# A two-layer diffusion backbone on 8 cores: rows scaled and squared one tile at a time, one group's queries cast on ScalarE, all filler work laid out again, the last two row tiles finished in halves

## The edit

`S` and `Y` become units of one tile each, and every list of PROGRAM is laid anew with them. Each `Y` unit has a number for its engine; all lists give 0, VectorE, so the ScalarE form is not used. In the opening, the first square of K0[2] moves ahead of query 3, its other three are spread behind it, and the four of K0[3] and the unit QC of row tile 3 move into the first attention stage. For group S0[0] alone ScalarE also casts the queries. The last two row tiles (LAST) are squared in two halves, the first as soon as its half is there; VectorE adds the two sums and EPS, GpSimd does only the pow; the scale and the store are done in halves. The six attention lists are laid anew in the same manner and are cut here.

```diff
+QUERIES_ON_SCALAR = (S0[0],)
...
-    (None, [("MA", 0, 0, 0), ("S", K0[0]), ("MA", 0, 0, 1), ("MA", 0, 1, 0), ("MA", 0, 1, 1), ("Y", K0[0]), ("MA", 0, 2, 0), ("MT", 0, 0),
-        ("MT", 0, 1), ("MA", 0, 2, 1), ("N", K0[0], 2), ("WQ", 0), ("MA", 0, 3, 0), ("MT", 0, 2), ("MA", 0, 3, 1), ("N", K0[0], 0), ("MT", 0, 3),
-        ("N", K0[0], 1), ("N", K0[0], 3), ("RM", K0[0]), ("S", K0[1]), ("Y", K0[1]), ("KV", K0[0], 0), ("KV", K0[0], 1), ("KX", K0[0]),
-        ("N", K0[1], 0), ("N", K0[1], 1), ("N", K0[1], 2), ("N", K0[1], 3), ("KX", K0[1]), ("KC", K0[0]), ("RM", K0[1]), ("KV", K0[1], 0),
-        ("KV", K0[1], 1), ("KT", K0[0]), ("Q", S0[0], 0), ("KC", K0[1]), ("RM", S0[0]), ("QC", S0[0], 0), ("Z", S0[0], 0), ("Q", S0[0], 1),
-        ("KT", K0[1]), ("Z", S0[0], 1), ("Q", S0[0], 2), ("QC", S0[0], 1), ("RL", K0[3]), ("XE", K0[0]), ("QT", S0[0], 0), ("WF", 0),
-        ("Q", S0[0], 3), ("Z", S0[0], 2), ("QT", S0[0], 1), ("S", K0[2]), ("QC", S0[0], 2), ("S", K0[3]), ("RL", S0[1]), ("QC", S0[0], 3),
-        ("Z", S0[0], 3)]),
-    (S0[0], [("RM", K0[3]), ("XE", K0[1]), ("QT", S0[0], 2), ("QT", S0[0], 3), ("Y", K0[2]), ("XE", K0[2]), ("N", K0[2], 3), ("N", K0[2], 2),
+    (None, [("S", K0[0], 0), ("S", K0[0], 1), ("MA", 0, 0, 0), ("MA", 0, 0, 1), ("S", K0[0], 2), ("S", K0[0], 3), ("Y", K0[0], 0, 0),
+        ("MA", 0, 1, 0), ("MA", 0, 1, 1), ("Y", K0[0], 1, 0), ("Y", K0[0], 2, 0), ("Y", K0[0], 3, 0), ("MA", 0, 2, 0), ("MT", 0, 0),
+        ("MT", 0, 1), ("N", K0[0], 2), ("WQ", 0), ("MA", 0, 2, 1), ("MA", 0, 3, 0), ("MT", 0, 2), ("MA", 0, 3, 1), ("N", K0[0], 0), ("MT", 0, 3),
+        ("RM", K0[0]), ("S", K0[1], 0), ("S", K0[1], 1), ("N", K0[0], 3), ("S", K0[1], 2), ("N", K0[0], 1), ("S", K0[1], 3), ("Y", K0[1], 0, 0),
+        ("Y", K0[1], 1, 0), ("Y", K0[1], 2, 0), ("Y", K0[1], 3, 0), ("KV", K0[0], 0), ("KX", K0[0]), ("KV", K0[0], 1), ("N", K0[1], 1),
+        ("N", K0[1], 0), ("N", K0[1], 2), ("N", K0[1], 3), ("KC", K0[0]), ("RM", K0[1]), ("KX", K0[1]), ("KV", K0[1], 0), ("KV", K0[1], 1),
+        ("Q", S0[0], 0), ("RM", S0[0]), ("KC", K0[1]), ("KT", K0[0]), ("QC", S0[0], 0), ("Q", S0[0], 1), ("Z", S0[0], 0), ("Q", S0[0], 2),
+        ("RL", K0[3]), ("QC", S0[0], 1), ("KT", K0[1]), ("Z", S0[0], 1), ("QT", S0[0], 0), ("WF", 0), ("S", K0[2], 0), ("Q", S0[0], 3),
+        ("Z", S0[0], 2), ("QT", S0[0], 1), ("XE", K0[0]), ("S", K0[2], 1), ("QC", S0[0], 2), ("Z", S0[0], 3), ("S", K0[2], 2), ("S", K0[2], 3)]),
+    (S0[0], [("Y", K0[2], 0, 0), ("S", K0[3], 0), ("S", K0[3], 1), ("S", K0[3], 2), ("RL", S0[1]), ("S", K0[3], 3), ("QC", S0[0], 3),
+        ("QT", S0[0], 2), ("XE", K0[1]), ("Y", K0[2], 1, 0), ("RM", K0[3]), ("QT", S0[0], 3), ("Y", K0[2], 2, 0), ("Y", K0[2], 3, 0),
+        ("XE", K0[2]), ("N", K0[2], 3), ("N", K0[2], 2), ("N", K0[2], 1), ("N", K0[2], 0), ("Y", K0[3], 0, 0), ("Y", K0[3], 1, 0),
+        ("Y", K0[3], 2, 0), ("idle", 4), ("Y", K0[3], 3, 0), ("KV", K0[2], 0), ("KV", K0[2], 1), ("N", K0[3], 3), ("N", K0[3], 0), ("XE", K0[3]),
...
@@ -385,6 +394,7 @@
 NORMS = {t: [u[2] for u in uses(("N",)) if u[1] == t] for t in [P0, P1] + K0 + K1 + S0[1:]}
 BEGUN = [u[1:] for u in uses(("OA",))]
 TURNED = [u[1] for u in uses(("NT",))]
+LAST = [(S1[1], 2), (S1[1], 3)]
 FINALS = [u[1:] for u in uses(("F",))]
 STATS = [(u[1], i) for u in uses(("S",)) for i in (u[2:] or range(4))]
 WHOLE = [u[1] for u in uses(("KX",))]
@@ -459,7 +469,7 @@
         scs = T("scs", [128, 16], F32)
         mdc = T("mdc", [128, 2, 24, 2], F32)
         gsc_s = T("gsc_s", [128, 2, 2, 8], F32)
-        ms = T("ms", [128, 36], F32)
+        ms = T("ms", [128, 38], F32)
         rstd = T("rstd", [128, 36], F32)
         half = T("half", [128, 8], F32)
         ss = T("ss", [128, 2, 8], F32)
@@ -565,6 +575,21 @@
             return cst[:, c:c + 1]
 
 
+        def rows_scaled(t):
+
+            tiles = [u[2:] for u in uses(("Y",)) if u[1] == t]
+            return [(who, t, [i for i, by in tiles if by == n][-1]) for n, who in enumerate(("dve_yb", "act_yb")) if any(by == n for _, by in tiles)]
+
+        def rows_wait(t, i, by):
+
+            first = [u[2:] for u in uses(("Y",)) if u[1] == t and u[3] == by][0] == (i, by)
+            src = ("K",) + t[1:] if t[0] == "S" else t
+            return (r1_free("Y", t) if first else []) + ([("pool_rstd", t, i)] if t == TILED else [("pool_rstd", src)] + xready(t) if first else [])
+
+        def queries_cast(t, i):
+
+            return ("act_kb" if t in QUERIES_ON_SCALAR else "dve_kb", t, "q", i)
+
         def norm_ends(t):
 
             return [("act_xn", t, [kp for kp in NORMS[t] if kp % 2 == 0][-1]), ("dve_xn", t, [kp for kp in NORMS[t] if kp % 2][-1])]
@@ -578,8 +603,9 @@
             read = [("acc", s, "kv", 1) if s[0] == "K" else ("acc", s, "b1")]
             return read + [("pool_xe", own_xn(s))] * (own_xn(s)[0] == "K")
 
+        NORM_FIRST = {t: [u[2] for u in uses(("N",)) if u[1] == t][0] for t in [u[1] for u in uses(("N",))]}
         R1_ORDER = [(u[0] if u[0] in ("Y", "Z") else "F", u[1]) for u in uses(("Y", "Z", "f"))
-                    if u[0] == "Y" or (u[0] == "Z" and u[2] == 0) or u[2:] == ("zp1",)]
+                    if (u[0] == "Y" and u[1:] == [v[1:] for v in uses(("Y",)) if v[1] == u[1]][0]) or (u[0] == "Z" and u[2] == 0) or u[2:] == ("zp1",)]
 
         def r1_free(kind, t):
             i = R1_ORDER.index((kind, t))
@@ -702,7 +728,9 @@
                 yield
 
             def normed(t, kp):
-                e.wait_ge(*at("dve_yb", t, 3))
+                if kp == NORM_FIRST[t]:
+                    for ev in rows_scaled(t):
+                        e.wait_ge(*at(*ev))
                 b = take((t, "n", kp), ("dve_xn" if kp % 2 else "act_xn", t, kp))
                 for kk in range(2):
                     for i in range(4):
@@ -767,7 +795,7 @@
                     xn_in(t)
                 if i == 0 and t in (S0[0], S1[0]):
                     e.wait_ge(*at("d_wiQ", t[1]))
-                b = take((t, "q", i), ("dve_kb", t, "q", i))
+                b = take((t, "q", i), queries_cast(t, i))
                 for k in range(8):
                     mm = first(e.matmul(banks[b], lhsT=xn_of(t)[:, k, i * 128:(i + 1) * 128], rhs=wi[:, k, QO:QO + 512],
                                   start=(k == 0), stop=(k == 7)))
@@ -1076,6 +1104,12 @@
                 e.activation(out=aside(i, ("act_ms", t, i)), in_=rows_of(t, i), func=AF.Square, scale=1.0 / 32.0,
                              accum_out=m[:, i:i + 1]).then_inc(*up("act_ms", t, i))
 
+            def norm_rows(t, i, by):
+                if by == 0:
+                    return
+                wait(*rows_wait(t, i, 1))
+                e.activation(out=ybf[:, i, :], in_=rows_of(t, i), func=AF.Identity, scale=cols_of(t)[1][:, i:i + 1]).then_inc(*up("act_yb", t, i))
+
             def normed(t, kp):
                 l, v = t[1], int(t[0] == "P")
                 if kp % 2:
@@ -1098,7 +1132,7 @@
                     if t == P1:
                         wait(("pv", BASE[S0[2]] - 1))
                     if t == K1[0]:
-                        wait(("dve_yb", K1[0], 3))
+                        wait(*rows_scaled(K1[0]))
                 e.activation(out=qset[s][0][:, i2 * 256:(i2 + 1) * 256].rearrange("p (i c) -> p i c", i=2), in_=bv[:, :, 0:128],
                              func=AF.Square).then_inc(*up("act_sq", t, "k", i2))
                 v0 = (0 if t[0] == "P" else 4 * t[2]) + 2 * i2
@@ -1116,6 +1150,9 @@
                 e.activation(out=qset[s][0].rearrange("p (j v d) -> p v j d", j=4, v=2),
                              in_=bank(t, "q", i).rearrange("p (v j d) -> p v j d", v=2, j=4),
                              func=AF.Square).then_inc(*up("act_sq", t, "q", i))
+                if t in QUERIES_ON_SCALAR:
+                    e.activation(out=qset[s][1].rearrange("p (j v d) -> p v j d", j=4, v=2),
+                                 in_=bank(t, "q", i).rearrange("p (v j d) -> p v j d", v=2, j=4), func=AF.Copy).then_inc(*up("act_kb", t, "q", i))
 
             def gates(t, i):
                 wait(("acc", t, "z", i))
@@ -1164,6 +1201,15 @@
 
                 x = tiles_of(t)[i]
                 c = 20 + 4 * ([P1] + S1).index(t) + i
+                if (t, i) in LAST:
+                    room = aside(i, ("act_msf", t, i))
+                    wait(("pool_acc", t, i, 0))
+                    e.activation(out=room[:, 0:512], in_=xb[:, x, 0:512], func=AF.Square, scale=1.0 / 32.0,
+                                 accum_out=ms[:, 34 + i:35 + i]).then_inc(*up("act_msf", t, i, 0))
+                    wait((acc_by(t, 1), t, i, 1))
+                    e.activation(out=room[:, 512:1024], in_=xb[:, x, 512:1024], func=AF.Square, scale=1.0 / 32.0,
+                                 accum_out=ms[:, c:c + 1]).then_inc(*up("act_msf", t, i))
+                    return
                 wait(("pool_acc", t, i, 0), (acc_by(t, 1), t, i, 1))
```

(77 more changed lines are left out.)

91 lines of the change are left out of this document (58 added, 33 removed).

## The program it belongs to

```python
D_MODEL, BATCH, SEQ, DEPTH, DEC_BATCH, DEC_SEQ, PAST_LEN = 1024, 16, 256, 2, 4, 2048, 256
N_HEADS, N_KV_HEADS, HEAD_DIM = 8, 2, 64        # attention 512 wide, conv 256, pool 256

def _rmsnorm(x, g):
    xf = x.astype(jnp.float32)
    y = xf * lax.rsqrt(jnp.mean(xf * xf, axis=-1, keepdims=True) + EPS)
    return (y * g.astype(jnp.float32)).astype(x.dtype)

def _layer(x, mod, norm_g, w_in, q_g, k_g, conv_w, conv_b, pool_w, pool_scale, w_out, angs, ctx_k, ctx_v):
    shift, scl, gate = jnp.split(mod, 3, axis=-1)
    xn = _rmsnorm(x, norm_g) * (1 + scl) + shift
    q, k, v, z_a, h_c, b_c, c_c, z_c, u_p, z_p = jnp.split(xn @ w_in, SPLIT_IDX, axis=-1)
    q = _rmsnorm(q.reshape(B, n, N_HEADS, HEAD_DIM), q_g)
    k = _rmsnorm(k.reshape(B, n, N_KV_HEADS, HEAD_DIM), k_g)
    # latent rows: rotary on q and k, cached context keys and values appended
    attn = _attend(q, k_all, v_all) * jax.nn.silu(z_a)
    conv = b_c * _short_conv(c_c * h_c, conv_w, conv_b) * jax.nn.silu(z_c)
    pool = _pool_mix(u_p, pool_w, pool_scale) * jax.nn.silu(z_p)
    return x + gate * (jnp.concatenate([attn, conv, pool], axis=-1) @ w_out), k, v

def reference(...):
    # mod = silu(c) @ w_ada[l] + b_ada[l]; two layers over x_prompt (16 x 256 rows), new k and v kept,
    # and over x_sample (4 x 2048 rows, with the cache); each result goes through _rmsnorm(., final_g)
    return (y_prompt, y_sample, new_k, new_v)
```

## Baseline

| | |
|---|---|
| measured | 976.72 us (975.64 to 980.29) |
| the profiled execution | 978.84 us; its slowest core's span 977.3 us; cores 964.0 to 977.3 us |
| busy, share of the span | PE 838.6 us (86%), DVE 560.7 (57%), ACT 613.1 (63%), POOL 313.0 (32%) |
| stretch 0 to 50 us | PE 22.15 us, DVE 7.40, ACT 5.93, POOL 7.93 busy, DMA share 0.96 |
| stretch 50 to 100 us | PE 30.90, DVE 34.07, ACT 26.79, POOL 24.84 busy, DMA share 0.84 |
| stretch 100 to 160 us | PE 50.15, DVE 34.90, ACT 40.37, POOL 19.21 busy, DMA share 0.48 |
| stretch 160 to 300 us | PE 128.26, DVE 91.51, ACT 90.75, POOL 38.57 busy |
| stretch 940 to 978 us | PE 22.37, DVE 20.52, ACT 15.97, POOL 12.95 busy |
| the 512 KB stores of the result | 2.6 us from issue to landing (median of 8) |
| VectorE's cast of a query tile | 0.68 us (L1343, in the chain at 82.61 us) |

### Profiler output for the unedited kernel

One profiled execution on the slowest core, in us unless ns is written; L12 is line 12 of the kernel. 1 busy time (PEld: TensorE's weight loads), 2 busy tenths in 40 slices (PEclk: granted clock), 3 DMA queues, 4 the chain that ended last, 5 costly groups with the idle time before them and its releaser, 6 DMA issues.

```text
span 977.3 us, 23211 instructions; the slowest of 8 cores (964.0 to 977.3 us)
## 1 busy us (share of the span) xinstructions
PE 838.6 (86%) x8796; PEld 467.1 (48%) x8796; DVE 560.7 (57%) x1152; ACT 613.1 (63%) x792; POOL 313.0 (32%) x375
## 2 busy tenths in 40 slices
PE   2666698998899879999998897998799879998994
PEld 0352554554545545555554565454544554454542
DVE  0258556777466757565664355662364654686465
ACT  0154784767455465567678789875676755666553
POOL 1145332132145024333321542413441203533513
PEclk9979799999799899999998898998788878999998
DMA  9995830328100001140334399230330000210022
...
DMA packets 41309, 74.67 MB, mean 76 GB/s; under 512 B 8880, under 2 KB 17328, under 8 KB 41200
## 3 DMA queue, kind: packets, MB, share of 16 engines
...
## 4 chain that ended last, share of the span: by engine, by line
PE 63%; DVE 12%; issue 9%; ACT 8%; POOL 3%; DMA 2%; SPq 2%; DVEq 1%; ACTq 0%; POOLq 0%
PE pp L824 13%; PE pp L999 10%; PE pp L894 9%; PE pp L969 9%; PE pp L772 5%; PE pp L795 4%; PE pp L731 3%; PE pp L709 3%; ACT pt L1204 2%; ACT pt L1076 2%; PE pp L689 2%; SPq L1867 2%; DVE R L1265 2%; DMA xb<-w_ada 1%; ACT xn L1087 1%
## 5 line engine op out<-in xcount | busy, mean ns | idle before, releaser
L1204 ACT ACTIVATE pt<-pp 128x1024 bf16<-128x1024 f32 x448 | 434.0, 1026 | 144.3 <-PE pp L969 135.0
L824 PE MATMUL pp<-xn,wi 128*128 128x512 bf16 x672 | 171.5, 389 | 1.2 <-DVE R L1343 0.7
L999 PEld LDWEIGHTS pp<-kv,pt 128*128 128x128 bf16 x2304 | 97.6, 99 | 62.6 <-issue 45.5
L999 PE MATMUL pp<-kv,pt 128*128 128x65 bf16 x2304 | 121.0, 196 | 6.0 <-DVE mixf L1552 3.2
L1732 POOL TENSOR_TENSOR xb<-R,xb 128x512 f32<-128x512 f32 x60 | 78.8, 1317 | 115.4 <-DVE R L1481 114.4
L969 PE MATMUL pp<-qg,kv 64*128 64x256 bf16 x1152 | 93.5, 279 | 10.1 <-ACT pt L1204 9.5
L824 PEld LDWEIGHTS pp<-xn,wi 128*128 128x128 bf16 x672 | 58.9, 99 | 58.0 <-issue 9.9
L1670 POOL TENSOR_SCALAR ss<-ss 128x8 f32<-128x8 f32 x42 | 9.8, 233 | 225.8 <-DVE ss L1305 225.5
L1481 DVE TENSOR_TENSOR R<-pp,gbc 128x512 f32<-128x512 f32 x64 | 43.6, 688 | 56.4 <-PE pp L894 43.7
L1677 POOL TENSOR_TENSOR rs<-ss,half 128x8 f32<-128x8 f32 x42 | 71.2, 1696 | 8.7 <-POOL ss L1670 8.4
L969 PEld LDWEIGHTS pp<-qg,kv 64*128 64x128 bf16 x1152 | 43.7, 95 | 62.9 <-issue 30.6
...
## 6 DMA issues: line engine op xcount, KB each, us to landing
...
```

Of the source, the lines that this page charges most:

```text
L824: mm = first(e.matmul(banks[b], lhsT=wi[:, k, FEATS[name]:FEATS[name] + 128], rhs=xn_of(t)[:, k, :], start=(k == 0), stop=(k == 7)))
L999: mm = e.matmul(banks[b][:, c:c + 65], lhsT=pt[:, g % NPT, x:x + 128], rhs=V[:, vt, ab, 0:65], start=(start and (kk, ab, i) == (0, 0, 0)), ...
L1204: e.activation(out=pt[:, g % NPT, :], in_=pp[:, st * 512:(st + 2) * 512], func=AF.Exp, scale=0.125)._wait_ge(*at("st", g)).then_inc(*up("a ...
```

## Forecast, written ahead of the run

TensorE was taken as the limit over most of the span, ScalarE's squares before the first exponentials, a serial five-engine chain at the end. 976.7 - 5.0 (start) - 1.2 (end) = 970.5 us, between 963 and 978 us.

## On the chip

Run time stayed within half a per cent, down by 0.34%.

The changed kernel takes 973.23 us, median of 20 runs, against 976.25 us for the kernel before in 20 runs beside it. The ratio is 0.9966, with a 95% interval of 0.995 to 0.9983: 3.3 us less. In some executions of most kernels here the cores of one die ran at a lower granted clock and the time was up to 11% longer: every ratio leaves these out, while a median is that of all executions.

The account below looks back on a forecast made before the run.

Parts of the forecast that it names:

- I count nothing for the lists laid anew in the middle, neither way: Attention stages between start and end: relaid filler lists leave TensorE's work as it is, so they were counted as 0 us.
- Together 5.0 us earlier ... most of the gain should stay: Start, before the first exponentials: 4.2 + 1.0 - 1.2 + 1.0 = 5.0 us earlier, as ScalarE's next idle stretch takes the moved squares.
- the 4.2 that the sum gave it: Start, ScalarE: taking the four squares of K0[3] out from before the exponentials saves 4.2 us, at 1.04 each.
- Together 1.2 us: End chain: 0.5 us from the halved square, 0.4 from the VectorE add, 0.3 from the halved scale and store.
- The half square: End chain: the second half of the square takes about 0.6 us in place of 1.06, 0.5 saved.
- the short sum on VectorE: End chain: the GpSimd add of 0.68 us becomes a short VectorE one, 0.4 us saved.
- The rival told ahead: First stage: keys wait for late K0[3] squares, 5.0 us given back, TensorE waits 5 more, about 982 us; slower by over 0.5%: 0.11.

## Looking back

### Why the prediction had the direction right and the size wrong

The prediction was 970.5 us, 6.2 us faster, as 5.0 us at the start, 1.2 us at the end and nothing in between. The time is 973.23 us, 3.3 us faster: inside the range of 963 to 978 us and faster as forecast, at half the forecast gain. That the number came out so near is luck: two changes that the sum left out, 9.3 us lost in the first attention stage and about 8.5 us won in the five later ones, nearly cancel.

**The main cause of the small gain is a burst of small writes that the new lists uncovered.** The kernel stores two gate rows of 1,024 values to DRAM as 2,048 writes of 4 bytes. Before, GpSimd asked for 2.1 MB of output weights just ahead of this store, and the writes trickled out between the weights' packets (34.8 us from issue to landing). In the new lists the weights are asked for behind the store, so the writes leave within 3 us but land only 21.6 us after their issue; meanwhile reads from memory crawl (84 packets, 0.17 MB, in 16 us), TensorE, ScalarE and VectorE stand still together, and TensorE runs at its lower clock for some 10 us more. The first attention stage grew from 138.1 to 147.4 us. Three runs show it from three sides; the ratios are to the kernel before, and that of the changed kernel is 0.9966. With the weights asked for earlier the stage took 138.7 us and the kernel 960.48 (ratio 0.9864). With the kernel before made to ask for them later, the stage took 145.9 us and the kernel 982.83 (1.0093), and engines stood still there before the first packet of the weights moved. With the order left as in the changed kernel, and the rows stored in runs of 64 bytes, the store landed after 1.4 us, the stage took 138.2 us and the kernel 959.63 (0.9835).

**"I count nothing for the lists laid anew in the middle, neither way" is the step that failed.** It stood for about -8.5 us in the five later stages and +9.3 us in the first, both larger than the sum that was forecast. The sum looked only at the work of the fillers (the units laid between the attention matmuls) on TensorE, which did stay as it was (1,444 matmuls in the first stage on core 1, before and after). It didn't ask which transfers are issued from a filler's place in the list, and what runs into them. The first stage's list had the unit `("MT", 0, 5)` moved behind the unit `("f", S0[1], "u1")`, GpSimd's pooling work; that the weights' load hangs on the former is in GpSimd's code.

**The 8.5 us of the later stages** are spread: 1.0, 1.8, 1.1, 2.3 and 2.3 us. Three of them repeat, 5.2 us together: the third stage takes 117.8 us in the median core in every run with the new lists and 119.6 in both with the old, the fourth 108.8 to 109.1 against 109.8 to 110.2, and the last 156.4 to 157.3 against 159.5 to 159.6. The other two don't: the second stage takes 182.6 to 184.0 us with the new lists and 183.2 to 183.8 with the old, and the fifth, in which most cores meet the burst of layer 1, took 133.4 us in the other run with the old lists. TensorE's idle time in the last stage fell from 10.2 to 8.5 us. Which moved unit gives this wasn't tried apart.

**"Together 5.0 us earlier ... most of the gain should stay" was right in its first half.** The forecast was that attention starts earlier because four squares no longer stand ahead of it, and that ScalarE's next idle stretch takes them. The first exponential came 4.2 us earlier, 96.4 in place of 100.5 us (93.8 to 94.6 in four more profiles with the same opening), and that stretch did take the four squares. But it was idle because the next keys' rows (group K0[2]) were on their way over VectorE and TensorE, and this way starts behind their own squares, not behind the exponentials: the first modulation of K0[2] came 10.09 us behind the first exponential in place of 8.07. With the four squares alone put back, the first exponential moved by 4.15 us and 2.57 us of that came back at the modulation. VectorE began to scale these rows at the same time in both, 98.80 and 98.98 us on core 1. The squares' part was worth 1.6 us, and not the 4.2 that the sum gave it.

**"Together 1.2 us" at the end was mis-sized: the halves gave 0.1 us.** With the last two tiles finished whole the ending took 19.57 us, with the halves 19.47. The half square was as forecast (0.61 us), and the short sum on VectorE took 0.21 us in place of 0.68 on GpSimd. But VectorE walks one list: the last tile's sum stood behind the two half scales of the tile ahead (964.50 to 965.83 us), while GpSimd had been free for it. The rest of the change made the ending 0.4 us longer besides (19.17 us before, 19.57 with the new lists and the last tiles whole); which part of it wasn't tried.

**The rival told ahead had the right place and the wrong reason.** It had the first stage's keys waiting for late squares, and 982 us. The first stage did give back more than the 5.0 us of the start, but by the burst: with the burst gone and the squares left where the change put them, the stage took 138.2 us. The later stages kept the kernel from that time.

**How it reaches the engines is not shown.** They stop inside runs of independent instructions, several at once (TensorE for 5.68 us between two matmuls of one group), which points at their code, read from memory while they run. In layer 1, 2,080 small packets went out at 654 to 657 us, and in the 15 us behind them the trace has a single transfer on core 0, a code block of 16 KB, while ScalarE stood for 4.61 us. With layer 1's rows in runs of 64 bytes as well, its stage took 126.7 us in place of 133.8. That late code loads are what stops the engines is an inference. In the worst stretch on core 1 two such blocks are 31 us apart (213.6 and 244.9 us), where with layer 0's rows in runs of 64 bytes they are 20 us apart (208.0 and 228.4); but engines that stand still also ask for their next block later, and no block lands as the pause ends, at 229.5 us. The Trainium skill, "Runtime: NRT & Kernel Launch", section "Instruction fetch mechanics", says that each engine streams its code in blocks of 16 KiB over a DMA queue of its own, a cost "mostly hidden"; the trace agrees on the size of the block, and if the inference holds, this is a case in which the cost isn't hidden.

Why small writes slow the reads isn't measured here. The Trainium skill, "DMA: Bandwidth & Descriptors", section "Specifications", says that transfers under 512 bytes are done as read-modify-write. The runs with 64-byte rows, which are under that bound too, show no such pause in the stretch from the 64th to the 68th exponential (7.7 us), so the number of writes counts (128 in place of 2,048), or their size below 64 bytes; the two weren't told apart.
